# A hybrid encoder step on eight cores: v of blocks 0 and 1 first, h rows moved, one set of scan matmuls split by rows

### Which function is being tuned?

```python
h = rms_norm(x, norm_in_w) @ w_in                      # 1024 -> 5648 columns
u, v, g, z, xbc, dt_raw = jnp.split(h, SPLITS, axis=-1)
vn = layer_norm(v, ln_w, ln_b)
mixed = einsum('hts,bcshd->bcthd', w_mask, vn) + bs    # 128-token position chunks, 8 heads
a_out = u * mixed * silu(g)
xbc = silu(causal_conv(xbc, conv_state, conv_w, conv_b))
dt = softplus(dt_raw + dt_bias); a = -exp(a_log)
y, h_last = ssd_scan(xs, dt, a, bm, cm, h0, chunk=64)  # 16 heads of 64, 128 states
b_out = rms_norm((y + xs * d_skip) * silu(z), norm_w)
y = rms_norm(x + concat([a_out, b_out]) @ w_out, norm_f_w)
```

### What was edited?

Four things are done at once. The opening runs the v stages of blocks 0 and 1 ahead of the x, g and u of either; block 1's x is loaded before the first weights of x, g and u, and its h is turned by matmuls through half of MO and copied by ScalarE, with no store to DRAM. Block 1's xhat lies in the upper half of Wz, not loaded until then. In the steady blocks VectorE's h rows of the next block move from the v stage to the x, g and u stage, as do their stores and the transposing load; the squares move to its heads 4 to 7. In the scan, the `expo` matmuls (32 rows contracted) alternate between two row groups of 32 partitions and two banks, with `VA` and `sel` held twice; the `decay` matmuls are issued in another order. ScalarE scales a tile's final row after rstd2 of the next. The same ring order is kept by a list of readers instead of a formula.

```diff
+
+            for i in range(4):
+                sp.wait_ge(h_ready, i + 1)
+                ld_x[i].inc(nc.sync.dma_start(out=XF[:, i, :], in_=xin(4 + i)))
             sp.wait_ge(wcD_ready, 1)
             ld_ws[0].inc(nc.sync.dma_start(out=WS[0], in_=w3[:, :, OX:OX + 256]))
             sp.wait_ge(wcD_ready, 2)
             ld_ws[1].inc(nc.sync.dma_start(out=WS[1], in_=w3[:, :, OG:OG + 256]))
             sp.wait_ge(wcA_ready, 1)
             ld_ws[2].inc(nc.sync.dma_start(out=WS[2], in_=w3[:, :, OU:OU + 256]))
-            for i in range(4):
-                ld_x[i].inc(nc.sync.dma_start(out=XF[:, i, :], in_=xin(4 + i)))
 
         def pool_setup():
             def step(ins):
...
             wcA_ready.inc(nc.scalar.copy(out=Wv[:, :, 768:1024], in_=WS[3]))
+            for i in range(4):
+                act_squares(1, i)
+            act_rx(1)
...
                 step(nc.vector.tensor_scalar(out=diagD[:, j, :], in0=identF[:], scalar1=dsk_pp[:, j:j + 1], scalar2=None, op0=ALU.mult))
+            for i in range(2):
+                dve_h(1, i)
...
+            def turn_half(i, q):
+
+                pe.wait_ge(h_ready, 5 + i)
+                pe.wait_ge(xTt_ready, 4 + 2 * i + q)
+                for k in range(4):
+                    kk = 4 * q + k
+                    ins = nc.tensor.matmul(MO[:, 512 + k * 128:640 + k * 128], lhsT=hb[i % 2][:, kk * 128:(kk + 1) * 128], rhs=identB[:],
+                                           start=True, stop=True)
+                xTt_full.inc(ins)
+
+            def v_stage(m):
...
-                    va, vb = ring[(2 * i) % 6], ring[(2 * i + 1) % 6]
+
+                    tr = i - 1 if m == 0 else 3 if (m == 1 and i == 0) else -1
                     for kk in range(8):
+                        if kk == 4 and tr >= 0:
+                            turn_half(tr, 0)
                         lh = X[:, kk, i * 128:(i + 1) * 128]
                         nc.tensor.matmul(va, lhsT=lh, rhs=Wv[:, kk, 0:512], start=(kk == 0), stop=(kk == 7))
                         ins = nc.tensor.matmul(vb, lhsT=lh, rhs=Wv[:, kk, 512:1024], start=(kk == 0), stop=(kk == 7))
-                        dins = nc.tensor.matmul(MO[:, i * 16:(i + 1) * 16], lhsT=lh, rhs=Wv[:, kk, 1024:1040],
+                        if m == 1 and i == 0:
+                            if kk == 7:
+                                v_full.inc(ins)
+                            continue
+                        if i == 1:
+                            pe.wait_ge(dtr_ready, m)
+                        dins = nc.tensor.matmul(MO[:, d0 + i * 16:d0 + (i + 1) * 16], lhsT=lh, rhs=Wv[:, kk, 1024:1040],
                                                 start=(kk == 0), stop=(kk == 7))
                         if kk == 7:
                             v_full.inc(ins)
                             if i == n - 1:
                                 dt_full.inc(dins)
-                    if m > 0 and i == 0:
+                    if tr >= 0:
+                        turn_half(tr, 1)
+                    if m == 1 and i == 1:
+
+                        for kk in range(8):
+                            nc.tensor.matmul(MO[:, d0:d0 + 16], lhsT=X[:, kk, 0:128], rhs=Wv[:, kk, 1024:1040], start=(kk == 0), stop=(kk == 7))
+                    if m > 0 and i == (2 if m == 1 else 0):
...
                     pe.wait_ge(mx_ready, max(0, 8 * m + h - 1))
                     W = WmT if m < 8 else WmTs
                     for i in range(n):
                         ins = nc.tensor.matmul(MO[:, (h % 2) * 512 + i * 128:(h % 2) * 512 + (i + 1) * 128],
-                                               lhsT=xhat[:, i, h * 128:(h + 1) * 128], rhs=W[:, h, :], start=True, stop=True)
+                                               lhsT=xh(m)[:, i, h * 128:(h + 1) * 128], rhs=W[:, h, :], start=True, stop=True)
                     mix_full.inc(ins)
                 for c in range(8, 12):
-                    block(2 * n + 16 + c, Wx, c, (ld_wx[c // 2], 16), x_full)
+                    block((xraw_ready, 12 * m + c + 1), Wx, c, (ld_wx[c // 2], 16), x_full)
+
+            v_stage(0)
+            v_stage(1)
+            gate_stage(0)
+            gate_stage(1)
+            for m in range(2, NB):
+                v_stage(m)
+                gate_stage(m)
 
             for q, (tl, w) in enumerate(((tailp, 3), (tails, 12))):
...
+
+            def turn_copy(q):
+                act.wait_ge(xTt_full, 5 + q)
+                xTt_ready.inc(nc.scalar.copy(out=xT[1][:, 4 * (q % 2):4 * (q % 2) + 4, (q // 2) * 128:(q // 2 + 1) * 128], in_=v3(MO[:, 512:1024], 128)))
...
-                    act.wait_ge(mix_full, 8 * m)
-                    xhat_ready.inc(nc.scalar.activation(out=xhat[:, i, :], in_=R[:], func=AF.Identity, scale=rv[b], bias=nb[b]))
-                    if m > 0 and i == 1:
+                    if m == 1:
+                        act.wait_ge(wcA_ready, 2)
+                    else:
+                        act.wait_ge(mix_full, 8 * m)
+                    xhat_ready.inc(nc.scalar.activation(out=xh(m)[:, i, :], in_=R[:], func=AF.Identity, scale=rv[b], bias=nb[b]))
+                    if m >= 2 and i == 1:
                         act_dec(m - 1)
+                    if m == 0 and i > 0:
+                        turn_copy(2 * i - 2)
+                        turn_copy(2 * i - 1)
+                    if m == 1 and i == 0:
+                        turn_copy(6)
+                        turn_copy(7)
 
...
-                    if m > 0 and h % 2 == 1 and m + 2 < NB and h // 2 < ntil(m + 2):
-                        act_squares(m + 2, h // 2)
+                    if h >= 4 and m + 2 < NB and h - 4 < ntil(m + 2):
+                        act_squares(m + 2, h - 4)
                 for c in range(8, 12):
                     conv_in(c)
                     conv_out(c - 1)
...
@@ -862,22 +958,14 @@
                     conv_done.inc(ins)
...
-                        nc.vector.tensor_scalar(out=dtc[:, 0:w], in0=dtv[:, 0:w], scalar1=1e-37, scalar2=None, op0=ALU.max)
-                        dve.wait_ge(actot_full, m)
-                        dA_ready.inc(nc.vector.tensor_tensor(out=v3(dA[:, 0:w], 16), in0=v3(dtv[:, 0:w], 16),
-                                                             in1=a_bc.unsqueeze(1).to_broadcast([128, n, 16]), op=ALU.mult))
+                    if m > 0 and m + 1 < NB and 1 <= h < 1 + ntil(m + 1):
+                        dve_h(m + 1, h - 1)
+                    if m > 0 and h == 1:
+                        dve_dA(m)
                     if h == 3 and m < 8:
 
                         dve.wait_ge(ld_stg, 16 * (m + 1))
...
@@ -897,6 +985,15 @@
                     mx_ready.inc(nc.vector.scalar_tensor_tensor(out=o3, in0=p3, scalar=lnw_pp[:, h:h + 1], in1=c3, op0=ALU.mult, op1=ALU.add))
                 for c in range(8, 12):
                     conv(c)
+
+            v_stage(0)
+            dve_dA(0)
+            v_stage(1)
+            gate_stage(0)
+            gate_stage(1)
+            for m in range(2, NB):
+                v_stage(m)
+                gate_stage(m)
...
-                    if m == 0 and 3 <= h < 7:
-                        sp_hrow(1, h - 3)
-                        if h == 6:
-                            sp_hT(1)
+                    if m == 0 and 1 <= h < 5:
+                        sp.wait_ge(h_ready, 4 + h)
+                        ld_x[h - 1].inc(nc.sync.dma_start(out=XF[:, h - 1, :], in_=xin(7 + h)))
+                    if m > 0 and m + 1 < NB and 1 <= h < 1 + ntil(m + 1):
+                        sp_hrow(m + 1, h - 1)
+                        if h == ntil(m + 1):
+                            sp_hT(m + 1)
...
                 f, r = t // 2, t % 2
-                pe.wait_ge(ld_dec[f % 2], 32 * (f // 2 + 1))
+                pe.wait_ge(ld_dec[f % 2], 48 * (f // 2 + 1))
                 for b in range(2):
                     pe.wait_ge(*read_P[b])
-                    for q in range(4):
+
+                for q in range(4):
+                    for b in range(2):
                         k = 4 * b + q
-                        ins = nc.tensor.matmul(P[b][:, q * 128:(q + 1) * 128], lhsT=sel[:, k * 128:(k + 1) * 128],
-                                               rhs=VA[f % 2][:, 128 * r:128 * r + 128], start=True, stop=True)
-                    E_full.inc(ins)
-                    read_P[b] = (E_ready, 2 * t + b + 1)
+                        rows = slice(32 * b, 32 * b + 32)
+                        ins = nc.tensor.matmul(P[b][:, q * 128:(q + 1) * 128], lhsT=sel[rows, k * 128:(k + 1) * 128],
+                                               rhs=VA[f % 2][rows, 128 * r:128 * r + 128], start=True, stop=True)
+                        if q == 3:
+                            E_full.inc(ins)
+                            read_P[b] = (E_ready, 2 * t + b + 1)
 
             def inner(t, g):
...
                     inner(t, 0)
+                if t + 1 < 34:
+                    decay(t + 1, 1, 0)
                 if t >= 1:
```

(133 more changed lines are left out.)

63 lines of the change are left out of this document (29 added, 34 removed).

### What does the profiler show before the change?

One profiled execution on the slowest core, in us unless ns is written; L12 is line 12 of the kernel. 1 busy time (PEld: TensorE's weight loads), 2 busy tenths in 40 slices (PEclk: granted clock), 3 DMA queues, 4 the chain that ended last, 5 costly groups with the idle time before them and its releaser, 6 DMA issues.

```text
span 1237.4 us, 23545 instructions; the slowest of 8 cores (1226.6 to 1237.4 us)
## 1 busy us (share of the span) xinstructions
PE 1134.4 (92%) x7042; PEld 580.5 (47%) x7042; DVE 907.8 (73%) x1392; ACT 750.5 (61%) x1337; POOL 353.0 (29%) x270
## 2 busy tenths in 40 slices
PE   6877899999999999999967799999999999999886
PEld 4333444444444444444445345555555555555543
DVE  3575787878778787877875567777777777778874
ACT  4463755656565655655553457777777777777753
POOL 3321030211203030211231223333333333444724
PEclk9887999999999999999988789999999999999998
DMA  9999463636364463523334965665555666556444
GB/s 258 226 204 195 137 166 105 186 97 198 83 190 120 139 164 112 151 85 107 82 117 118 249 172 126 193 159 159 159 160 160 159 179 151 168 144 177 141 120 154
DMA packets 216191, 190.79 MB, mean 154 GB/s; under 512 B 86794, under 2 KB 190114, under 8 KB 213892
## 3 DMA queue, kind: packets, MB, share of 16 engines
q1 hardware_dynamic: 201662, 179.14, 50.5%
q0 software_dynamic: 13888, 10.00, 6.8%
q10 hardware_dynamic: 518, 0.15, 0.1%
HBM read 111.92 MB, written 70.41 MB: 147 GB/s over the span
## 4 chain that ended last, share of the span: by engine, by line
PE 65%; DVE 10%; issue 9%; DMA 7%; ACT 6%; SPq 1%; POOL 1%; DVEq 0%; another core or an unknown queue 0%; ACTq 0%; POOLq 0%
PE R L606 24%; PE MO L1306 10%; PE R L1197 9%; PE MO L1314 9%; DVE acc L859 5%; DMA Wg<-w_in 4%; PE R L1218 2%; PE R L1229 2%; PE R L1248 2%; PE R L1264 2%; DMA Wz<-w_in 2%; DMA Wst<-gmlp_ws 1%; PE MO L653 1%; DVE sA L839 1%; PE R L1241 1%
## 5 line engine op out<-in xcount | busy, mean ns | idle before, releaser
L859 DVE SCALAR_TENSOR_TENSOR acc<-raw,cst,acc 128x512 f32<-128x512 bf16 (+1 forms) x324 | 268.5, 835 | 83.5 <-ACT raw L754 51.4
L936 POOL TENSOR_TENSOR aTr<-mx,ug 128x512 bf16<-128x512 f32 (+1 forms) x72 | 91.0, 1264 | 396.9 <-DVE mx L897 396.9
L606 PE MATMUL R<-xT,Wx 128*128 128x512 bf16 (+1 forms) x864 | 190.9, 369 | 7.7 <-ACT xhat L731 7.7
L746 ACT ACTIVATE acc<-R,cst 128x512 f32<-128x512 f32 (+1 forms) x108 | 81.0, 750 | 137.2 <-PE R L606 137.0
L1643 POOL TENSOR_TENSOR XR<-XR,nf_bc 128x1024 f32<-128x1024 f32 x34 | 80.3, 2362 | 276.9 <-ACT XR L1426 276.9
L1396 ACT ACTIVATE Mt<-R 128x512 bf16<-128x512 f32 x136 | 77.4, 596 | 109.9 <-PE R L1218 107.0
L606 PE MATMUL R<-xT,Wu 128*128 128x512 bf16 (+1 forms) x576 | 133.2, 375 | 10.7 <-DMA Wu<-w_in 10.5
L1197 PE MATMUL R<-xT,Wz 128*128 128x512 bf16 (+1 forms) x576 | 133.4, 378 | 4.1 <-ACT silz L1390 4.1
L606 PE MATMUL R<-xT,Wg 128*128 128x512 bf16 (+1 forms) x576 | 131.8, 373 | 3.9 <-DMA Wg<-w_in 3.9
L1306 PE MATMUL MO<-Wo,aT 128*128 128x512 bf16 x544 | 132.1, 387 | 0.0
L1314 PE MATMUL MO<-Wo,bT 128*128 128x512 bf16 x544 | 123.0, 379 | 0.0
(11 more groups left out here) (245 smaller groups left out, 1890.5 us busy)
## 6 DMA issues: line engine op xcount, KB each, us to landing
XF<-xp SPq DMA_DIRECT2D x32, 512.0 KB, 4.6
XR<-xp SPq DMA_DIRECT2D x32, 512.0 KB, 3.7
yp<-XR SPq DMA_DIRECT2D x32, 512.0 KB, 3.6
actd<-actb SPq DMA_DIRECT2D x96, 128.0 KB, 1.9
aT<-atd SPq DMA_DIRECT2D x17, 512.0 KB, 5.2
atd<-aTr SPq DMA_DIRECT2D x64, 128.0 KB, 2.3
xTd<-xT SPq DMA_DIRECT2D x8, 1024.0 KB, 4.9
xT<-xTd SPq DMA_DIRECT2D x8, 1024.0 KB, 6.3
```

The lines of the kernel that those rows point to most:

```text
L606: ins = nc.tensor.matmul(ring[k % 6][:, 0:T], lhsT=W[:, kk, c * 128:(c + 1) * 128], rhs=X[:, kk, 0:T], start=(kk == 0), stop=(kk == 7))
L746: nc.scalar.activation(out=acc[:, c % 3, 0:T], in_=P, func=AF.Identity, scale=cwb[:, c, 3:4], bias=cwb[:, c, 4:5])
L859: ins = nc.vector.scalar_tensor_tensor(out=A, in0=src, scalar=cwb[:, c, k:k + 1], in1=A, op0=ALU.mult, op1=ALU.add)
L936: aT_ready.inc(nc.gpsimd.tensor_tensor(out=aTr[h % 4][:, 0:T], in0=mx[:, h % 2, 0:T], in1=ug[h % 2][:, 0:T], op=ALU.mult))
```

### How long did it take before?

| | us |
|---|---|
| time, median of 3 runs (lowest to highest) | 1245.93 (1236.63 to 1397.32) |
| the profiled execution's own time | 1238.45 |
| its span on the slowest core (all cores: 1226.6 to 1237.4) | 1237.4 |
| TensorE busy (PE) | 1134.4, 92% |
| VectorE busy (DVE) | 907.8, 73% |
| ScalarE busy (ACT) | 750.5, 61% |
| GpSimd busy (POOL) | 353.0, 29% |

### Did it help?

Slower: a run takes 0.99% more time than it did.

The changed kernel took 1252.01 us (median of 20 runs, 1248.50 to 1317.38) against 1243.46 us for the kernel before (median of 20). The ratio is 1.0099, with a 95% interval of 1.0074 to 1.0125: 1% slower, where 3% faster was forecast. Runs in which one die was held at a lower clock are left out of every ratio in this document.

A forecast was written before the change was run, and what follows sets the result against it. TensorE was taken as the engine everything waits for in the opening and first phase, and nearly always busy in the scan; 18 + 9 + 8 = 35 us off the profiled 1238 us gave 1203 us, range 1183 to 1230.

The forecast's parts named there:

- 18 in the opening: Opening: block 1's v stage ahead of block 0's weight-bound stage fills TensorE while weights load; 18 us off.
- 9 in the steady blocks: Steady blocks: VectorE's h rows leave the v stage, about halving 18.6 us of xhat waits; 9 us off.
- 8 in the scan: Scan: row-split pairing of the eight expo matmuls saves at best 13 us over 34 tiles; 8 us taken.
- a few us: Opening: cost of 32 added turning matmuls, eight ScalarE copies and block 1's x going ahead of weights.
- x of block 1 going ahead of weights costs a few us: Opening: loading block 1's x before weights, together with the turning matmuls and copies, costs a few us back.
- the 10.5 us of waits for Wu: Opening and first phase: TensorE's load waits of 10.5 us, which should nearly go.
- the 7.88 us idle between 100 and 150 us: Opening: TensorE's idle time in that stretch, most of which should go with the load waits.
- 18.6 us of waits for xhat: Steady blocks: TensorE's waits for the layer-norm output, to be about halved, giving 9 us.
- The strongest way to slower: Steady x, g, u stage: VectorE paces it, 26 h rows add 33 us; weights 7 us later; about 1278 us; slower 0.07.
- busy, so it counts directly: Scan: TensorE is busy 146.36 of 150 us, so matmul time saved there counts directly.

### Why was the prediction wrong?

The forecast was 1203 us, 35 us below the kernel before: 18 in the opening, 9 in the steady blocks, 8 in the scan. The measured time was 1252.01 us, a ratio of 1.0099. The opening is why the change got slower; that the other terms were too high as well shows in the best run, with the opening repaired in two places, which came only 0.5% below the kernel before.

**The main cause is the opening, and in it the loop by which block 1's h is turned.** The forecast took block 1's v stage as work that fills TensorE while weights load, and the turning as "a few us": 32 short matmuls and eight copies. The waits for weights did go. But each tile's second turned half waits for ScalarE to copy the first out of the one half of MO, and this copy stood behind the tile's xhat, so behind its whole layer norm. A tile took 11 us, TensorE waited 23.5 us for copies, and its granted clock between 60 and 100 us fell to 0.71 on the slowest core (0.91 on that of the kernel before). Block 2 started 18.7 us later than before. When only the copies were moved ahead of the layer norm on ScalarE, with every instruction kept, block 2 started 19.2 us earlier, and the ratio went from 1.0099 to 0.9957. With the old opening put back beside the new steady blocks and scan the ratio was 0.9987. The step that failed is the pricing of an added stage by its instructions' durations, when its order made it a chain across three engines.

**"x of block 1 going ahead of weights costs a few us"** was right in size and incomplete in reason. The load of Wg's first quarter landed some 15 us later, and ScalarE, which casts it in order, began its first layer norm at 58.74 us instead of 46.30. With that cast alone moved to GpSimd, the opening ended 4.4 us earlier.

**The 18 us gain in the opening was too high even without the loop.** With the copies ahead of the layer norm and that cast on GpSimd, the opening ended 4.5 us earlier than before the change. The forecast doesn't break its 18 us down; the 10.5 us of waits for Wu and the 7.88 us idle between 100 and 150 us that it names come to 18.4 together, but one of those waits, 3.83 us, lies in that stretch and so stands in both. TensorE's waits from 45 us to the v stage of block 2 were 17.5 us in all; with the two repairs 9.6 us stood there, 7.0 for the turned halves' copies and 2.6 for Vag (VectorE's rows for the decays) where the gating of block 1 now follows that of block 0 directly, and the first layer norm's statistics came 2.8 us later.

**The steady blocks gave 6.8 us against 9, but not for the reason given, so the nearness is partly luck.** The forecast halved 18.6 us of waits for xhat. From the first statistics row of a v stage to the first gating row of its block the time fell from 23.9 to 20.5 us in block 5, since the h rows had left: 19.2 us over blocks 2 to 8, twice the forecast. But the eight heads that take the rows in went from 34.0 to 37.1 us, 17.0 us over the same blocks. The strongest way to slower that the forecast named, VectorE pacing that stage, is thus there, at about half of its 33 us. Of the 6.8 us the moved rows leave 2.2; the other 4.6 came between a block's last gating row and the next v stage, and what made them is open (1.8 of them stood with the old opening put back).

**In the scan the matmuls did pair, and the 8 us did not come.** The forecast reasoned that at 146.36 busy us of 150 matmul time counts directly. The eight expo matmuls (32 rows contracted) take 0.33 instead of 0.80 us; about 0.20 of that is the pairing, 6.8 us in 34 tiles and so near the forecast, and 0.27 a wait for ScalarE's silu of z that the new order took away. Yet a tile stayed at 15.10 us. TensorE waits 0.27 us longer ahead of the state matmuls, whose banks ScalarE is still reading, and 0.28 us longer ahead of the decay matmul that was moved forward, for CBm. This ledger is read from the rows; no run removed both waits, and with that decay matmul alone put back a new wait made the tile 15.6 us. The Trainium skill, "TensorEngine Tiling (Array Packing)", section "PSUM Bottleneck", says that tiling speeds up TensorE but not the emptying of PSUM, which may become the bottleneck after a fourfold speedup; the 0.27 us wait for ScalarE's exponentials agrees with it, at two row groups. The step that failed is "busy, so it counts directly": from the start of the expo matmuls ScalarE needs 2.90 us, a table load of 1.28 us among them, until both banks are read out, and the output matmuls behind could start 3.25 us after that start instead of 3.41. ScalarE left 0.16 us of the 0.47 to be had there, and the wait for CBm took it.

### What carries over to other kernels?

Before work is moved into an idle stretch, follow the buffer that it goes through: who empties it, and what stands ahead of that step in the emptying engine's own order. A small copy that frees a single buffer belongs ahead of a long dependent chain, not behind it; here that order alone was worth 1.4% of the time. And where an engine is 98% busy and everything around it is nearly as tight, shortening one group pays only as far as the next bank to be read out allows. Before a group's length is taken as its price, look inside it: of the 0.80 us of the expo group 0.27 were a wait between its two halves.

### What did the runs show of the hardware?

The mask multiplication on VectorE (bf16, two SBUF operands) took 1.22 us when no GpSimd operation ran beside it, and up to 2.82 us when one did (the changed kernel, all cores); in the changed scan its mean rose from 1471 to 1742 ns by a shift in time alone, and fell to 1323 ns without GpSimd's last multiplication. VectorE's rows for ye, which read one operand from PSUM, took 0.69 us whether or not one did. The Trainium skill, "SBUF — State Buffer", section "SBUF: two separate sides", says that VectorE and GpSimd share a port pair that one of them holds for a whole instruction while the other blocks; the stretched multiplication agrees with it. Here this cost VectorE time and the kernel almost none, as the run without that multiplication showed.

Two groups of 32 contracted rows, issued in turn to two row groups and two banks, ran at the same time: eight matmuls of 128 columns started within 0.19 us, where four issued one behind another to one row group took 0.17 us from the first start to the last.
